# A long convolution's block transform at 256 half-bin frequencies on folded tiles, with filter tiles folded and split one stage earlier

**Profiler page.** The page is one execution under the profiler, slowest core; times in us unless marked ns, Lnnn a source line. Parts: engine busy times, 40 slices in busy tenths (PEclk is TensorE's granted clock), DMA queues, the critical chain, the costliest instruction groups (busy, mean ns, idle before and its releaser), DMA issues. The chain is left out here.

```text
span 1058.2 us, 16276 instructions; the slowest of 8 cores (1039.1 to 1058.2 us)
## 1 busy us (share of the span) xinstructions
PE 910.0 (86%) x5970; PEld 790.7 (75%) x5970; DVE 639.5 (60%) x1129; ACT 521.5 (49%) x1013; POOL 467.5 (44%) x329
## 2 busy tenths in 40 slices
PE   4587889799899999798998889889899679996795
PEld 1237878678788889688997889879878568775784
DVE  4745981863844434153753774946836748988586
ACT  5535854643656566233556737447366153332451
POOL 0344221240432517344442753925726225777592
PEclk9757989989999999899999999989989889998998
DMA  8946653643656535679562243322410345540571
GB/s 253 353 157 199 191 180 105 199 154 100 186 173 193 186 113 177 213 212 313 157 167 65 71 130 121 90 74 97 128 54 21 127 156 189 193 156 1 144 259 40
DMA packets 89596, 161.30 MB, mean 152 GB/s; under 512 B 9640, under 2 KB 53482, under 8 KB 88365
## 3 DMA queue, kind: packets, MB, share of 16 engines
q1 hardware_dynamic: 87790, 154.50, 46.1%
q0 software_dynamic: 1728, 5.77, 1.4%
HBM read 127.74 MB, written 32.51 MB: 151 GB/s over the span
## 5 line engine op out<-in xcount | busy, mean ns | idle before, releaser
L172 PE MATMUL pb<-uh,wh 128*128 128x260 f32 x768 | 227.5, 296 | 10.3 <-POOL ul L1320 6.8
L174 PE MATMUL pb<-uh,wl 128*128 128x260 f32 x768 | 221.5, 288 | 0.0
L173 PE MATMUL pb<-ul,wh 128*128 128x260 f32 x768 | 221.2, 288 | 0.0
L172 PE MATMUL pp<-uh,wh 128*128 128x256 f32 (+2 forms) x544 | 176.2, 324 | 14.4 <-DVE wl L953 11.1
L173 PE MATMUL pp<-ul,wh 128*128 128x256 f32 (+2 forms) x544 | 170.9, 314 | 0.0
L174 PE MATMUL pp<-uh,wl 128*128 128x256 f32 (+2 forms) x544 | 170.7, 314 | 0.0
L172 PEld LDWEIGHTS pb<-uh,wh 128*128 128x128 f32 x768 | 149.2, 194 | 15.3 <-DVE wl L1468 9.9
L173 PEld LDWEIGHTS pb<-ul,wh 128*128 128x128 f32 x768 | 150.0, 195 | 0.6 <-issue 0.2
L174 PEld LDWEIGHTS pb<-uh,wl 128*128 128x128 f32 x768 | 149.3, 194 | 0.0
L770 POOL TENSOR_TENSOR wl<-wide,wh 128x1024 fp32r<-128x1024 f32 x28 | 67.1, 2396 | 178.5 <-ACT wh L863 178.5
L1320 POOL TENSOR_TENSOR ul<-ur,uh 128x260 fp32r<-128x260 f32 x120 | 106.2, 909 | 83.9 <-ACT uh L1402 60.7
(11 more groups left out here) (276 smaller groups left out, 1958.6 us busy)
## 6 DMA issues: line engine op xcount, KB each, us to landing
wide<-in_w_in SPq DMA_DIRECT2D x58, 512.0 KB, 5.4
ur<-u_dram SPq DMA_DIRECT2D x60, 260.0 KB, 3.6
wm<-in_w_mod SPq DMA_DIRECT2D x8, 1024.0 KB, 11.0
wide<-in_x SPq DMA_DIRECT2D x16, 512.0 KB, 5.1
u_dram<-tok SPq DMA_DIRECT2D x32, 256.0 KB, 3.1
bm<-in_bias SPq DMA_DIRECT2D x8, 768.0 KB, 6.3
wide<-in_near SPq DMA_DIRECT2D x10, 512.0 KB, 7.0
wide<-in_lru_gate SPq DMA_DIRECT2D x8, 640.0 KB, 5.5
```

Source lines behind the costliest of these rows:

```text
L172: pe.matmul(bank, wh, xh, start=first, stop=False)
L173: pe.matmul(bank, wh, xl, start=False, stop=False)
L174: return pe.matmul(bank, wl, xh, start=False, stop=last)
```

**Old kernel.**

| what | value |
|---|---|
| median of 3 runs (lowest to highest) | 1057.68 us (1056.49 to 1061.4) |
| profiled execution, its own time | 1060.09 us |
| its span on the slowest core (core 2) | 1058.2 us; the 8 cores: 1039.1 to 1058.2 us |
| 83 to 435 us, near stage | PE busy 325.71 us, DVE 194.19, ACT 198.71, POOL 119.55; granted clock 0.95; DMA 170 GB/s |
| 435 to 846 us, all-token stage | PE 360.35, DVE 244.08, ACT 207.72, POOL 201.44; 0.93; 124 GB/s |
| 852 to 964 us, transform up to the last token product | PE 108.57 (462 matmuls), DVE 87.01, ACT 36.28, POOL 70.55; 0.98; 154 GB/s |
| 964 to 1058 us, its end and the last stage | PE 67.69, DVE 67.07, ACT 36.14, POOL 55.58; 0.91; 125 GB/s |

**Computes.**

```python
def long_conv_bidir(u, h_fwd, h_bwd):
    length = u.shape[1]
    kern = jnp.concatenate([h_fwd, jnp.zeros_like(h_fwd[:1]), jnp.flip(h_bwd[1:], 0)], 0)
    u_f = jnp.fft.rfft(u.astype(jnp.float32), n=2 * length, axis=1)
    k_f = jnp.fft.rfft(kern, n=2 * length, axis=0)
    return jnp.fft.irfft(u_f * k_f[None], n=2 * length, axis=1)[:, :length]

def hyena_mix(z, conv_w, conv_b, h_fwd, h_bwd, d_skip):
    z = dwconv_centred(z, conv_w, conv_b)
    x0, x1, v = jnp.split(z, 3, axis=-1)
    w = x1 * v
    y = long_conv_bidir(w, h_fwd, h_bwd).astype(w.dtype) + d_skip * w
    return x0 * y
```

**Modification.** The transform is taken at half-bin frequencies and on folded blocks: of a block of 256 rows the sum and the difference of row i and row 255 - i are formed (the filter's lags are generated in mirrored order, so that there it is the sum and difference of two tiles). Each frequency row then needs one folded tile of 128 where it needed two tiles. The near stage loads the filter tiles, folds them on GpSimd, rounds them on ScalarE, takes the low half on GpSimd and stores both halves from GpSimd's queue. The all-token stage folds w on GpSimd ahead of the turn. The transform stage loads both halves of 18 filter tiles (six buffers, loaded after the stage has begun) and splits nothing of them itself; of four rows instead of five, each is a full sum over two neighbouring filter blocks on TensorE, which takes the place of the sign step on VectorE. One of GpSimd's four additions in a block becomes a subtraction on VectorE.

```diff
@@ lists and near stage @@
+            if at < 3 * NFT:
+                ORDER.append(("filter", divmod(at, 3)))
...
+            def lag_columns(dram, r):
+                b, c = divmod(r, 2)
+                return dram[2 * b:2 * b + 2, :, c * OWN:(c + 1) * OWN].rearrange("i p c -> p i c")
...
+                    def load_filter(r):
+                        after(sp_, folded, 2 * r)
+                        sp_.dma_start(lags[:, :, :], lag_columns(filt_dram, r)).then_inc(lags_in, 16)
+                    load_filter(0)
...
+                        if what == "filter" and n[1] == 1 and n[0] + 1 < NFT:
+                            load_filter(n[0] + 1)
...
+                        if what == "filter":
+                            r, step = n
+                            if step == 0:
+                                pool.wait_ge(lags_in, 16 * r + 16)
+                                after(pool, lags_out, 32 * r)
+                                for i, op in enumerate((ALU.add, ALU.subtract)):
+                                    g.tensor_tensor(lags_fold[:, i, :], lags[:, 0, :], lags[:, 1, :], op).then_inc(folded, 1)
+                            if step == 2:
+                                pool.wait_ge(lags_split, r + 1)
+                                g.tensor_tensor(lags_fold[:, :, :].bitcast(F32R), lags_fold[:, :, :], lags_high[:, :, :], ALU.subtract).then_inc(lags_low, 1)
+                                pool.dma_start(lag_columns(fh_dram, r), lags_high[:, :, :]).then_inc(lags_out, 16)
+                                pool.wait_ge(lags_low, r + 1)
+                                pool.dma_start(lag_columns(fl_dram, r), lags_fold[:, :, :]).then_inc(lags_out, 16)
...
+                        elif what == "filter" and n[1] == 1:
+                            r = n[0]
+                            act.wait_ge(folded, 2 * r + 2)
+                            after(act, lags_out, 32 * r)
+                            s_.copy(lags_high[:, :, :].bitcast(F32R), lags_fold[:, :, :]).then_inc(lags_split, 1)
@@ all-token stage @@
-                            for i in range(4):
-                                load_lags(sp_, i)
...
-                            after(pool, wt_mm, 2 * (q - NCH - 1))
-                            g.tensor_tensor(wx[:, q % 2, j // 2, :], cb[:, (i - 1) % 4, :], cb[:, i % 4, :], ALU.mult).then_inc(prd_done, 1)
+                            n = q - NCH
+                            after(pool, fold_done, 2 * n)
+                            g.tensor_tensor(wx[:, 0, j // 2, :], cb[:, (i - 1) % 4, :], cb[:, i % 4, :], ALU.mult).then_inc(prd_done, 1)
+                            if j == NW - 1:
+                                pool.wait_ge(prd_done, NB * (n + 1))
+                                after(pool, wt_mm, 2 * n)
+                                first, second = wx[:, 0, :, 0:P], wx[:, 0, :, CO - 1:P - 1:-1]
+                                g.tensor_tensor(wx[:, 1, :, 0:P], first, second, ALU.add).then_inc(fold_done, 1)
+                                g.tensor_tensor(wx[:, 1, :, P:CO], first, second, ALU.subtract).then_inc(fold_done, 1)
...
-                            pe.wait_ge(prd_done, NB * (q + 1))
+                            pe.wait_ge(fold_done, n + 1)
@@ transform stage @@
-            FILTER_ROWS = (R0, R1, A0, B0, I1)
+            FILTER_ROWS = [((0, 0), (1, 4)), ((0, 1), (1, 5)), ((1, 2), (0, 6)), ((1, 3), (0, 7))]
...
-            HR, NPR = 3, 5
-            raw = lag_tiles
-            gh = sb(cx, "gh", [P, 4, 512], F32R)
-            gl = sb(cx, "gl", [P, 4, 512], F32R)
+            HR, NPR = 3, 4
+            lag_tiles = sb(cx, "lag_tiles", [P, 2, GR, 512], F32R)
...
-            ORDER = [("filter", 0)]
+            ORDER = []
             for j in range(NCORES):
-                ORDER += [("filter", j + 1), ("tokens", j)]
+                ORDER += [("filter", j), ("tokens", j)]
...
-                        after(sp_, gl_done, n - 3)
-                        load_lags(sp_, n)
+                        after(sp_, g_mm, NM * (n // 2 - 2))
+                        for i, src in enumerate((fh_dram, fl_dram)):
+                            sp_.dma_start(lag_tiles[:, i, n % GR, :].bitcast(F32), src[n]).then_inc(g_land[n % GR], 16)
...
+                    for n in (0, 3, 1, 2):
+                        lags(n)
                     blocks(0)
                     blocks(1)
...
-                                st(g.tensor_tensor(yr, yr, p[0], ALU.add))
-                                g.tensor_tensor(yr, yr, p[1], ALU.subtract).then_inc(yr_done, 1)
+                            g.tensor_tensor(yr, yr, p[0], ALU.add).then_inc(yr_done, 1)
...
-                            pe.wait_ge(gl_done, 2 * g + 2)
-                            for m, row in enumerate(FILTER_ROWS):
+                            for n in range(2 * g, 2 * g + 4):
+                                pe.wait_ge(g_land[n % GR], 32 * (n // GR) + 32)
+                            for m, parts in enumerate(FILTER_ROWS):
...
-                                for i in range(2):
-                                    s = (2 * g + i) % 4
-                                    mm = three(pe, pg[:, n % 4, :], table(tabh, i, row), table(tabl, i, row), gh[:, s, :], gl[:, s, :], i == 0, i == 1)
+                                for i, (half, row) in enumerate(parts):
+                                    s = (2 * (g + i) + half) % GR
+                                    mm = three(pe, pg[:, n % 4, :], table(tabh, row), table(tabl, row), lag_tiles[:, 0, s, :], lag_tiles[:, 1, s, :], i == 0, i == 1)
...
-                            for m, row in enumerate((R0, R1, I0, I1)):
-                                for i in range(2):
-                                    mm = three(pe, pw[:, m, :], table(tabh, i, row), table(tabl, i, row), th_[:, j % 2, i, :], tl_[:, j % 2, i, :],
-                                               i == 0, i == 1)
+                            for m in range(4):
+                                mm = three(pe, pw[:, m, :], table(tabh, m), table(tabl, m), th_[:, j % 2, m // 2, :], tl_[:, j % 2, m // 2, :], True, True)
...
-                            for m in range(NM) if g else ():
...
-                                v.scalar_tensor_tensor(o, pg[:, n % 4, :], sign[:, 0:1], o, ALU.mult, ALU.add).then_inc(spec_done, 1)
-                            for n in range(2 * g + 4, min(2 * g + 6, NFT)):
-                                low(n)
...
+                            v.tensor_tensor(p[3], imag, f[:, REAL, :], ALU.mult).then_inc(prod_done, 1)
+                            dve.wait_ge(prod_done, NPR * j + 2)
+                            if j == 0:
+                                v.tensor_tensor(yr, p[0], p[1], ALU.subtract).then_inc(yr_done, 1)
+                            else:
+                                v.tensor_tensor(p[0], p[0], p[1], ALU.subtract).then_inc(minus_done, 1)
```

More of the change, by code:

```diff
@@ L68, in shape_constants @@
     f = {}
-    lag = np.concatenate([OWN * (core - g) + np.arange(OWN) for g in range(NLAG)])
+    mirrored = np.concatenate([np.arange(P), np.arange(OWN - 1, P - 1, -1)])
+    lag = [OWN * (core - g) + mirrored for g in range(NLAG)]
+    lag = np.concatenate(lag)
     t = np.abs(lag) / np.float32(L)
@@ L76, in shape_constants @@
     f["deltas"] = np.abs(np.linspace(math.log(1e-2) / 0.3, math.log(1e-2) / 1.5, 512))[None]
-    n = np.arange(OWN)
-    fr = np.arange(OWN)
-    th = 2 * np.pi * np.outer(n, fr) / NPT
+    w = 2 * np.pi * (np.arange(OWN) + 0.5) / NPT
+    alternating = (-1.0) ** np.arange(OWN)
+    th = np.outer(np.arange(P) - (OWN - 1) / 2, w)
     re, im = np.cos(th), -np.sin(th)
[L83 to L94, removed]
+    f["dft"] = np.stack([re, im, -alternating * im, alternating * re], 1).reshape(P, 8, P)
+    th = np.outer(w, np.arange(OWN) - (OWN - 1))
+    inv = np.concatenate([np.cos(th), -np.sin(th)], 0) * 2 / NPT
     f["idft"] = inv.reshape(4, P, OWN).transpose(1, 0, 2)
-    f["sign"] = ((-1.0) ** np.arange(P))[:, None]
     f["halo"] = np.tile([[float(core > 0), float(core < NCORES - 1)]], (P, 1))
@@ L134, in build_trunk @@
     filt_dram = dram("filt_dram", (NFT, P, 512))
+    fh_dram, fl_dram = dram("filt_high", (NFT, P, 512)), dram("filt_low", (NFT, P, 512))
     gate_dram = dram("gate_dram", (P, D))
@@ L647, in build_trunk @@
             tok = sb(cx, "tok", [P, 2, CH])
+            lags = sb(cx, "lags", [P, 2, OWN])
+            lags_fold = sb(cx, "lags_fold", [P, 2, OWN])
+            lags_high = sb(cx, "lags_high", [P, 2, OWN])
+            def lag_columns(dram, r):
+                b, c = divmod(r, 2)
+                return dram[2 * b:2 * b + 2, :, c * OWN:(c + 1) * OWN].rearrange("i p c -> p i c")
             pp = ps(cx, "pp", [P, 2, CH])
@@ L788, in _ @@
                             g.tensor_scalar(pr[:, h, :], pr[:, h, :], q[:, 4:5], None, ALU.mult).then_inc(scaled, 1)
+                    pool.wait_ge(lags_out, 32 * NFT)
                 @block.tensor
@@ L1066, in build_trunk @@
         near.close()
```

(92 more changed lines are left out.)

23 lines of the change are left out of this document (11 added, 12 removed).

**Effect.** New time over old: 1.015, so slower.

The changed kernel takes 1077.17 us (median; the kernel before 1057.09 us beside it), a ratio of 1.015 with a 95% interval of 1.009 to 1.021: slower by 1.5%, where 2.6% faster was forecast. Some executions of either kernel are slower throughout, at a lower granted clock on one group of four cores; all ratios leave these out, while the medians in us count them.

The account below looks back on a forecast made before the run. TensorE was taken to set the pace in the transform stage, where the change acts most. Terms of -42 + 5 + 2 + 1.5 + 5 gave about -28 us: 1030 us, range 1017 to 1045.

Parts of the forecast that it names:

- The transform's own length: Transform stage: 462 TensorE products become 288, 42 us less; 5 us added back for waits on transfers and hand-offs.
- VectorE and GpSimd kept up: Transform stage: at 8.6 us a block, VectorE needs 7.4 to 8.1 us and GpSimd 7.8 us; both just fit.
- The transfers were the tight point: Transform stage: some 22 MB must land in about 72 us, 310 GB/s; busiest slices reach 390 to 407.
- The start of the transform: Before the first filter product: filter tiles cannot load ahead, 2 MB takes 5.4 us, so it starts some 2 us later.
- The near stage: Near stage: some 90 us of added GpSimd work nearly all hidden; 5 us taken for scalings, ScalarE work and traffic.
- The fold of w: Ahead of the last turn, end of the all-token stage: one wider GpSimd operation, 1.5 us.
- The strongest way to a slower end: Near-stage folds and transfers hold GpSimd and SyncE, 1.5 us a piece, 80 us: about 1110 us; slower given 0.05.

**Why the prediction was wrong.**

**The main cause.** The change moves work out of the transform stage, where most of the forecast gain came, into two stages whose GpSimd looked idle and was not free. Without its filter work in the near stage the changed kernel took 1049.02 us instead of 1077.17 (ratio to the kernel before 0.991 instead of 1.015), with the near stage back from 379.0 to 349.9 us. Without the fold of w in the all-token stage it took 1059.53 us, with that stage back from 403.9 to 388.8 us. Together these are 44 us of stage length against 33 us gained.

**The transform's own length: nearly right.** The forecast was 462 products going to 288, 42 us less, and 5 us given back to transfers and hand-offs. Measured: 111.2 to 78.2 us, 33.0 us less, so that 9 us were given back. VectorE and GpSimd kept up, as argued, with 46.8 us of waits for TensorE left on VectorE; its new subtraction, put at 2.5 to 3.2 us, took 1.38 us. The transfers were the tight point: apart from the wait ahead of the first product TensorE waited 9.0 us for filter halves on core 2 (21.9 less 12.9), and TensorE's clock in the stretch was 0.93 where it had been 0.98.

**The start of the transform: too small.** The forecast was 2 us for filter halves that can no longer be loaded ahead. The stretch from the last all-token product to the first filter product grew by 7.3 us, and the forecast had 3.5 us for it with the last fold. On core 2 SyncE issues the first load at 878.1 us and the first product starts at 887.1 us, 9.0 us later; eight loads must be issued one behind the other and land first. Some 1.3 us of the 7.3 are the fold ahead of the last turn (that wait was 6.33 us, then 7.67), where the forecast had 1.5 us.

**The near stage: the step that failed.** The forecast put 90 us of GpSimd work beside a GpSimd that was idle for two thirds of the stage, called nearly all of it hidden, and took 5 us. The work was well sized: GpSimd was busy for 198.74 us of the stage instead of 119.55. But it costs 29 us. Idle time of GpSimd was read as free, and three parts of the cost can be told apart.
First, GpSimd's work itself, and VectorE slows beside it. With GpSimd's folds and subtractions alone (no casts, no transfers) the near stage was 12.3 us longer than with nothing, and the same 488 instructions of VectorE took 205.7 us instead of 195.1. That it goes by way of VectorE is argued and not shown: most of TensorE's waits that grew end on VectorE or on ScalarE, and only 0.9 us of the growth on GpSimd, but no run has GpSimd's work without its effect on VectorE. In the profile of before there is a stretch with little room for a slower VectorE (core 2; the first number behind the length is TensorE's busy time, the third VectorE's):

```profile
116.00:143.00 27.00, 24.85 (x194) 24.43 (x195) 24.84 (x50) 23.04 (x47) 9.46 (x4) 0.94 0.65 206
```

Moving the work (with the casts, without the transfers) behind that stretch gave only 4.7 of 15.1 us back.
Second, the transfers: without the 54 loads and stores the near stage fell from 379.0 to 365.0 us. On core 2, of 13.8 us between these two, 8.3 are idleness of TensorE and 5.5 its busy time for the same products (325.21 us, then 330.72). GpSimd waited 25.1 us for its own stores ahead of the next fold, as there is one buffer, and ScalarE, which works through its list in order, waited 16.4 us for folds; transfers of weights landed 6.2 us after their issue instead of 4.9 (core 4). Which of these carries the 14 us was not told apart. SyncE standing at the folds is not the bulk of it: with the loads in GpSimd's queue its 90 us of waits went and the near stage took 383.0 us, with some 13 us more of issuing on GpSimd.
Third, ScalarE's casts, 11 us of work, cost 2.8 us.

**The fold of w: the second step that failed.** The forecast took 1.5 us, for the last turn alone, and nothing for the seven before it. It costs 15 us. Turns come in pairs, one pair for each group of tiles. In the profile of before TensorE already waited for GpSimd's product at every second pair, 2.5 us each time; a wait that ends on an engine warns that work added to that engine ahead of it may not be hidden. With the fold the four waits are 4.7 us long and the last one 7.7:

```profile
PE pw L1411 <- POOL wide L1358: 26.6, 5, 7.7
```

for the changed kernel, where the kernel before has

```profile
PE pw L1381 <- POOL wide L1329: 16.4, 5, 6.3
```

(the waits of core 2 in all). That is 10.2 us, of which the last wait's 1.3 us fall behind the stage, so 8.9 us in it. A smaller part is TensorE's clock. Behind a wait it can fall to 1.2 GHz, at which the 260-column products start 0.22 us apart instead of 0.12. The timelines of core 2 below show two turns of the kernel before, after 2.50 and 2.51 us of idleness, the first with the clock up (granted 1.00 up to 674.0 us), the second with it down (0.51 from 743.2 to 746.5 us), and one of the changed kernel, after 4.73 us (0.50 up to 704.1 us). Over the eight cores the clock was down behind 24 of 32 such turns before and behind all 32 after. From the start of a turn to that of the 25th product behind it took 5.10 us on average before and 5.96 us after, so four turns lose 3.4 us more. Waits and clock together make 12.3 us of the 13.8 to 15.1; the rest is not accounted for.

```profile
669.91 0.66 PE L1381 MATMUL pw<-ident,wide 128*128 128x128 f32 x4 [2.50 <-POOL wide L1329]
...
670.53 0.29 PE L173 MATMUL pb<-ul,wh 128*128 128x260 f32 x1
670.65 0.29 PE L174 MATMUL pb<-uh,wl 128*128 128x260 f32 x1
670.78 0.28 PE L172 MATMUL pb<-uh,wh 128*128 128x260 f32 x1
...
742.38 0.66 PE L1381 MATMUL pw<-ident,wide 128*128 128x128 f32 x4 [2.51 <-POOL wide L1329]
...
743.24 0.41 PE L172 MATMUL pb<-uh,wh 128*128 128x260 f32 x1
743.45 0.42 PE L173 MATMUL pb<-ul,wh 128*128 128x260 f32 x1
743.67 0.42 PE L174 MATMUL pb<-uh,wl 128*128 128x260 f32 x1
```

```profile
699.59 1.12 PE L1411 MATMUL pw<-ident,wide 128*128 128x128 f32 x4 [4.73 <-POOL wide L1358]
...
700.72 0.42 PE L166 MATMUL pb<-ul,wh 128*128 128x260 f32 x1
700.93 0.42 PE L167 MATMUL pb<-uh,wl 128*128 128x260 f32 x1
701.15 0.42 PE L165 MATMUL pb<-uh,wh 128*128 128x260 f32 x1
```

This account of the waits is not a remedy, though. With the turns one tile later the waits for the fold fell to 1.9 us and the clock stayed up behind 26 of 32 of them, and the stage was still 404.0 us long: up to 8.9 us were waited for ahead of the gate products instead. With the turns two tiles later the stage took 410.8 us, and the stretch behind it 4 us less. So the fold costs 15 us, shown; that it does so by lengthening a chain over GpSimd, SyncE's ordered queue and the gates' input, of which the turn is one point only, is argued from these two runs and not shown.

**What stays open.** The end of the kernel, from the last token product on, is 4 us longer in the changed kernel and 2 to 5 us longer in every experiment; its clock was 0.88 instead of 0.91 on core 2. Nothing was run on it, and the forecast had no term for it. And the two removals were run one by one, not together; by their stage lengths a kernel with neither would be at about 1033 us (1077 less 29 and 15), near the 1030 us of the forecast, an estimate.

**The strongest way to a slower end** named in the forecast was the right place, the folds and transfers in the near stage's pieces, at 0.5 us a piece (29 us over 56) instead of the 1.5 us it supposed. It got too small a chance, and the sum only a sixth of what it took.

**What to carry to other kernels.**

Work moved onto an engine that is idle is not hidden by that: look at who slows beside the engine or stands behind it in a queue or an order, and at the stretches in which that neighbour is full. A wait of TensorE that already ends on an engine, however short, is a warning for anything added ahead of it. And a total in the list of waits is no price: the 90 us of SyncE went without a gain, and so did 12 us of TensorE's waits for the fold, which came back ahead of the gate products. Only runs that left the work out told what it cost.

**What the runs showed of the hardware.**

VectorE can stand still behind a single GpSimd instruction. In the run with GpSimd's folds and subtractions alone, two-element operations of VectorE (core 2; duration in ns, least, median and most) took 160 ns mostly and up to 2385 ns, which is the length of one 1024-column GpSimd subtraction, 2390 ns at the median:

```profile
L1018 DVE TENSOR_TENSOR sq<-est x33: 160/160/2385, 88.0 to 384.6; 128x2 f32<-128x2 f32 x33
```

Those long subtractions are the stage's own: with no filter work at all the same operation reached 2382 ns.

In the transform stage of the changed kernel (core 4), beside a GpSimd that is busy for about half of the time, products with one input in PSUM never varied, while the subtraction of two SBUF tiles went from 1211 to 1998 ns:

```profile
L1822 DVE TENSOR_TENSOR prod<-pw,spec x8: 1211/1214/1214, 907.5 to 978.4; 128x1024 f32<-128x1024 f32 x8
...
L1829 DVE TENSOR_TENSOR prod<-prod x7: 1211/1215/1998, 919.1 to 981.8; 128x1024 f32<-128x1024 f32 x7
```

The Trainium skill's page "SBUF — State Buffer", section "SBUF: two separate sides", says that VectorE and GpSimd share a pair of ports that one of them holds for the whole instruction, so that the other one stands still; it names for VectorE an operation with two SBUF inputs (against one of GpSimd that reads SBUF) and one in a mode that uses two ports. The traces agree in that the delay reaches a whole GpSimd instruction and spares the products that read PSUM. In the same run as the first line a two-element operation with a single SBUF input, 169 ns at the median, took up to 521 ns; whether it ran in such a mode no run here shows.

The longer TensorE had waited ahead of a turn, the more often its clock was at 1.2 GHz behind it: in 6 of 32 cases after 1.9 us (turns one tile later), in 24 of 32 after 2.5 us (kernel before), in 32 of 32 after 4.7 us (changed kernel). After 4.73 us it was so for some 4.5 us. The Trainium skill's page "TensorE: Matmul & The Clock Gate", section "What's actually happening", has it that the slow clock is the engine's resting state and activity lifts it; the granted clock in the rows of the changed kernel's turn agrees, 0.50 from 699.6 to 704.1 us and 0.99 from there to 707.0 us under unbroken work.

A transfer of 256 KB issued from GpSimd's queue occupied it for 725 to 894 ns, the 36 of them for 26.9 us in the near stage (core 2 of the changed kernel).
